# Input chunks and weight places of the linear layers moved apart in SBUF

## What was changed

Each chunk of `h_hi` begins 2 elements (8 bytes) further from the one before it than its 512 elements, each of `h_lo` 8 elements (32 bytes) further. The places of `w_hi` are 4 elements (16 bytes) further apart than their 1024, those of `w_lo` 16 elements (64 bytes), and the first of `w_lo` begins 2 elements (8 bytes) into its tile. Each of the four tiles is 64 elements longer, so all tiles behind them move up by multiples of 256 bytes. The four weight tiles that lie in `h_hi` and `h_lo` at the end remain contiguous. The instructions and their order are the same.

```diff
+H_HI_GAP, H_LO_GAP, H_SIZE = 2, 8, 4160
+W_HI_GAP, W_LO_GAP, W_LO_START, W_SIZE = 4, 16, 2, 3136
...
+def stepped(tensor, start, count, size, gap):
+
+    return tensor[:, start:start + count * (size + gap)].rearrange("p (k n) -> p k n", n=size + gap)[:, :, 0:size]
...
-        h_hi = sb(whole, "h_hi", [P, KC, T], F32R)
-        h_lo = sb(whole, "h_lo", [P, KC, T], F32R)
+        h_hi_all = sb(whole, "h_hi", [P, H_SIZE], F32R)
+        h_lo_all = sb(whole, "h_lo", [P, H_SIZE], F32R)
+        h_hi, h_lo = stepped(h_hi_all, 0, KC, T, H_HI_GAP), stepped(h_lo_all, 0, KC, T, H_LO_GAP)
...
-        w_hi = sb(whole, "w_hi", [P, KEPT, SLOT], F32R)
-        w_lo = sb(whole, "w_lo", [P, KEPT, SLOT], F32R)
+        w_hi_all = sb(whole, "w_hi", [P, W_SIZE], F32R)
+        w_lo_all = sb(whole, "w_lo", [P, W_SIZE], F32R)
+        w_hi, w_lo = stepped(w_hi_all, 0, KEPT, SLOT, W_HI_GAP), stepped(w_lo_all, W_LO_START, KEPT, SLOT, W_LO_GAP)
...
-                return tuple(h[:, at:at + 2, :].rearrange("p k n -> p (k n)") for h in (h_hi, h_lo)), W["down2"] - 1 if m < DOWN2_KEPT else t - DOWN2_KEPT
+                return tuple(h[:, at * T:(at + 2) * T] for h in (h_hi_all, h_lo_all)), W["down2"] - 1 if m < DOWN2_KEPT else t - DOWN2_KEPT
```

## What the kernel has to compute

```python
z = h @ w_in[l]                                   # first block: q, k, v, gate and conv inputs
x = x + mod_l[2] * _mix_out(att, z, ...)          # ... @ w_out
gate, up = jnp.split(h @ w_up, 2, axis=-1)        # _conv_ffn, 1024 -> 2 x 2816
return (jax.nn.silu(gate) * up) @ w_down          # 2816 -> 1024
...
proj = h @ w_in[l]                                # second block
merged = sigmoid(g_att) * y_att + sigmoid(g_conv) * y_conv
x = x + rms_norm(merged @ w_out[l], norm_mix_post[l])
u = causal_dwconv(h @ w_up[l], conv_ffn_w[l])     # 1024 -> 2 x 2816
x = x + rms_norm((gelu(g) * a) @ w_down[l], norm_ffn_post[l])
```

## Where the time went without the edit

| What | Value |
|---|---|
| Measured time, median of 3 | 1345.18 us |
| Span of the profiled execution | 1344.0 us |
| TensorE matmul, busy | 1328.5 us (99%) |
| TensorE weight load, busy | 1105.3 us (82%) |
| VectorE, busy | 826.2 us (61%) |
| ScalarE, busy | 628.5 us (47%) |
| Granted TensorE clock in the 40 slices | 9 tenths or more in each |

### Its profile

One profiled execution on the slowest core, in us unless ns is written; L12 is line 12 of the kernel. 1 busy time (PEld: TensorE's weight loads), 2 busy tenths in 40 slices (PEclk: granted clock), 3 DMA queues, 4 the chain that ended last, 5 costly groups with the idle time before them and its releaser, 6 DMA issues.

```text
span 1344.0 us, 17461 instructions
## 1 busy us (share of the span) xinstructions
PE 1328.5 (99%) x6892; PEld 1105.3 (82%) x6892; DVE 826.2 (61%) x1171; ACT 628.5 (47%) x911; POOL 54.6 (4%) x73
## 2 busy tenths in 40 slices
PE   9999999999999999999999999999999999999998
PEld 7787877888888888889988778788898888888886
DVE  5679875685554443334535544444877866666897
ACT  6646768453333333223424555333734333434764
POOL 0000000000001111111000000000000500000000
PEclk9999999999999999999999999999999999999999
DMA  9834412323357677776232212233604625333764
GB/s 375 312 124 149 147 49 86 136 95 141 141 188 190 176 191 178 197 187 170 90 110 66 76 63 71 71 95 116 197 17 168 263 94 141 110 97 115 220 205 139
DMA packets 55152, 193.46 MB, mean 144 GB/s; under 512 B 6368, under 2 KB 8672, under 8 KB 53664
## 3 DMA queue, kind: packets, MB, share of 16 engines
q1 hardware_dynamic: 46448, 156.04, 34.8%
q0 software_dynamic: 8624, 36.31, 10.8%
HBM read 184.46 MB, written 28.05 MB: 158 GB/s over the span
## 4 chain that ended last, share of the span: by engine, by line
PE 92%; DVE 4%; ACT 2%; issue 1%; DMA 0%; SPq 0%; DVEq 0%; ACTq 0%
PE banks L681 25%; PE banks L685 25%; PE banks L682 25%; PE banks L1438 3%; PE banks L1437 3%; PE banks L1436 3%; PE banks L1002 1%; PE banks L845 1%; PE banks L856 1%; PE banks L985 1%; PE banks L848 1%; PE banks L1257 1%; PE banks L1293 1%; DVE w_lo L2079 1%; PE banks L973 1%
## 5 line engine op out<-in xcount | busy, mean ns | idle before, releaser
L681 PE MATMUL banks<-h_hi,w_hi 128*128 128x512 f32 (+1 forms) x1248 | 469.7, 378 | 1.0 <-DVE w_lo L2079 0.5
L682 PE MATMUL banks<-h_hi,w_lo 128*128 128x512 f32 (+1 forms) x1248 | 465.2, 374 | 0.0
L685 PE MATMUL banks<-h_lo,w_hi 128*128 128x512 f32 (+1 forms) x1248 | 460.4, 375 | 0.8 <-DVE h_lo L2433 0.2
L2079 DVE TENSOR_TENSOR w_lo<-raw_w,w_hi 128x1024 fp32r<-128x1024 f32 (+2 forms) x215 | 252.4, 1180 | 238.5 <-ACT w_hi L1474 238.3
L1474 ACT ACTIVATE w_hi<-raw_w 128x1024 fp32r<-128x1024 f32 (+2 forms) x215 | 214.6, 1003 | 193.2 <-PE banks L685 168.7
L681 PEld LDWEIGHTS banks<-h_hi,w_hi 128*128 128x128 f32 x1248 | 234.8, 188 | 47.7 <-issue 6.1
L682 PEld LDWEIGHTS banks<-h_hi,w_lo 128*128 128x128 f32 x1248 | 235.0, 188 | 40.5
L685 PEld LDWEIGHTS banks<-h_lo,w_hi 128*128 128x128 f32 x1248 | 231.4, 188 | 44.9 <-DVE h_lo L2433 1.7
L681 PE MATMUL banks<-a_hi,w_hi 128*128 128x512 f32 (+1 forms) x198 | 72.5, 366 | 0.0
L682 PE MATMUL banks<-a_hi,w_lo 128*128 128x512 f32 (+1 forms) x198 | 72.3, 365 | 0.0
L685 PE MATMUL banks<-a_lo,w_hi 128*128 128x512 f32 (+1 forms) x198 | 72.3, 365 | 0.0
(11 more groups left out here) (353 smaller groups left out, 1911.6 us busy)
## 6 DMA issues: line engine op xcount, KB each, us to landing
raw_w<-in_w_ffn_up SPq DMA_DIRECT2D x44, 512.0 KB, 4.4
raw_w<-in_w_up SPq DMA_DIRECT2D x44, 512.0 KB, 4.0
down_sums<-in_w_down POOLq DMA_DIRECT2D x40, 512.0 KB, 5.3
raw_w<-down_sums SPq DMA_DIRECT2D x25, 512.0 KB, 4.2
raw_w<-in_ada_rows SPq DMA_DIRECT2D x24, 512.0 KB, 4.1
early<-in_ada_turned SPq DMA_DIRECT2D x8, 1024.0 KB, 17.9
raw_w<-in_w_gates SPq DMA_DIRECT2D x16, 512.0 KB, 3.2
raw_w<-in_w_ffn_down SPq DMA_DIRECT2D x16, 448.0 KB, 4.1
```

Source lines behind the costliest of these rows:

```text
L681: e.matmul(dst, lhs_hi, rhs_hi, start=first, stop=False)
L682: e.matmul(dst, lhs_lo, rhs_hi, start=False, stop=False)
L685: return e.matmul(dst, lhs_hi, rhs_lo, start=False, stop=last)
L2079: e.tensor_tensor(lo[:, 0:n], raw[:, i % RAW, 0:n], hi[:, 0:n].bitcast(F32), ALU.subtract).then_inc(s_lo, 1)
```

## Forecast, written ahead of the run

The prediction took TensorE to bound the kernel and summed change of pace times 3216 matmuls reading h: 0 us likeliest, 39 us won or 10 us lost otherwise. It forecast 1345 us, range 1328 to 1352 us.

## On the chip

Run time went up by 1.5%.

The changed kernel took 1365.52 us (median of 4 runs, 1365.44 to 1365.62) beside 1345.11 us for the kernel before: a ratio of 1.015, with a 95% interval of 1.0136 to 1.0165. It is 20.4 us slower.

The account below looks back on a forecast made before the run.

Parts of the forecast that it names:

- what bounds the kernel, and that only TensorE's pace counts: Whole kernel: TensorE busy 1328.5 of 1344.0 us; ScalarE and VectorE copies don't reach the end; sum is pace change times matmuls.
- a fixed cost of starting a matmul, which stays: Matmuls reading h: the roughly 12 ns beyond columns stays whatever the places, so 0 us change in the likeliest case.
- some 12 ns per matmul that aren't columns: 512-column matmuls: 214 ns for columns against a pace of 0.225 to 0.227 us leaves about 12 ns to win.
- a collision of the input's reads with those of the weights: 3216 matmuls reading h: if the 12 ns were this and vanished, 39 us less, 1306 us; chance of faster 0.37.
- The comparison that looked like a test: Matmuls reading a, elsewhere in memory, take the same 389 ns as those reading h: no sign that pace depends on place.
- a cost common to all chunks: Chunks before lie whole multiples of 512 elements apart, so the profile rows can't exclude such a cost; no size of its own.
- The rival: Matmuls reading h: 8-byte starts break read alignment, 3 ns on each of 3216, 10 us, 1355 us; chance of slower 0.21.
- three forms that read h alone: Count of affected matmuls: three forms of 1072 that read h, 3216 in all, multiplied by the change of pace.

## Review

### Why the prediction was wrong

**The cause.** The change takes away the common remainder to 256 bytes that all inputs and weight blocks had. In the trace a weight load begins 2 to 4 ns after the start of the matmul before it and takes 188 of the 227 ns until the next one, so TensorE reads the next weight block while it streams the input. How the two reads lie against each other in memory sets how soon the next matmul can start: 226.7 ns after the last one in the kernel before, about 232 ns on average after the change. Some 4170 matmuls of 512 columns at 4.6 to 5.3 ns more make 20.7 us, beside 20.4 us measured. With the weights' places moved apart by 256 bytes instead, the kernel took 1345.36 us, as before; with all chunks and places moved together by 64 bytes it took 1350.24 us, and there the linears whose input and weights had both moved ran at 226.7 ns, while those whose weights alone had moved ran at 233.3 ns. Starts 8 bytes off cost as well, in the old relation too: with all four tiles moved together by 8 bytes the kernel took 1362.80 us.

**Right: what bounds the kernel, and that only TensorE's pace counts.** The prediction said that TensorE never waits in these linears, so copies on ScalarE and VectorE don't reach the end and the sum is pace times matmuls. Busy time of TensorE rose by 20.4 us, those of VectorE and ScalarE by 0.3 and 0.5 us, and a weight load took 188 ns before and after.

**The step that failed: "a fixed cost of starting a matmul, which stays", 0 us.** The prediction found some 12 ns per matmul that aren't columns, suspected a collision of the input's reads with those of the weights, and took the cost for fixed. Measured by starts, the rest is 226.7 - 512/256 x (226.7 - 120.0) = 13.3 ns, 120.0 ns being the pace of 256 columns in the trace of the kernel before; the prediction's 12 ns came from modelled lengths and was near. It isn't fixed: with the weights 64 bytes out of their relation to the input it was 20.0 ns for 512 columns (233.3 ns), and between 12 and 28 ns after the change (starts 225 to 241 ns apart). That the places of the two reads bear on it was the right suspicion, on the wrong side: the kernel before had the better of the relations that were run, and the change lost it.

**The comparison that looked like a test and wasn't one.** The prediction read that a (the hidden values of the first feed-forward layer), "a tile elsewhere in memory", has the same 389 ns as h, as a sign that places don't matter. Both tiles begin 128 bytes beyond a multiple of 256, and so does every float32r tile there, by the starts that the allocation gives them. The tile was elsewhere, but not in what counts. The prediction did say that its rows can't exclude a cost common to all chunks. The starts of the tiles and chunks, modulo powers of two, would have shown that no row could test it.

**The rival was priced too low in both factors.** Slower was told as 3 ns on the 3216 matmuls that read h, 10 us. Measured were 5.0 ns on 3143 matmuls of h with w, 15.7 us, and another 5.0 us on matmuls that read the moved weights with other tiles (a, its counterpart a2 in the second block, and att and cnv, the outputs of attention and convolution there), or with h the other way round (w as the input). These the prediction left out, since it counted three forms that read h alone. With the weights' places alone changed, a's linears lost the same 5 ns, and the kernel took 1364.03 us. The reason given for the rival, 8-byte starts, is a part of it: all four tiles 8 bytes later, in the old relation, cost 17.5 us, but h's chunks 64 bytes apart, without any 8-byte start, cost 14.5 us.

**The two halves of the change don't add up.** With h's gaps alone the kernel took 1362.39 us, 17.1 us more; with the weights' alone, 18.7 us more; together 20.4. Either part alone takes most of the pace that the two together take. Which share of the whole is the 8-byte grid and which the lost relation can't be told apart from these runs.

**The two read ports.** The Trainium skill, page "SBUF — State Buffer", section "Who interferes with whom", gives TensorE two independent read ports, one for the moving operand and one for weight loads, and says that it never waits on anyone. This case's traces don't bear the independence out in time: a's linears ran at 226.7 and 233.3 ns with the same instructions, where the weights alone had moved by 64 bytes, and here the measurement decides. The Trainium skill, page "SBUF — State Buffer", section "Operand start alignment", asks for a start at a multiple of the element size alone, and says that this is about legality, not speed; the 17.5 us for starts 8 bytes later agree with that reservation.

**What stays open.** Which part of the memory is behind it isn't shown, nor that the two reads collide: nothing in the trace names a wait. That the loss belongs to the input's read against the weights' is shown by a's linears, whose inputs lay as before. The grid that a start must keep, in the old relation, lies above 8 and at or below 64 bytes; nothing between was run by itself. With all four tiles 8 bytes later, the first of the two 5632-wide linears ran at 233.3 ns and the second at 231.1 ns, at the same starts modulo 256 bytes: what else sets the pace there isn't known. Whether 128 bytes out of relation is as good as 256 wasn't isolated, since each chunk's loss passes to its neighbours.

### What to carry to other kernels

Before judging a change of places on a kernel in which TensorE streams without idle time, write down the starts of inputs and weights modulo 256 bytes: where they all agree and the matmuls have 512 columns, leave them, and pad by multiples of 256 bytes, which cost nothing here (1345.36 us). Take the pace from the distance between starts, over two dozen matmuls, and not from the lengths; one ns there was 4 us here. And a comparison of two tiles says something on placement only if their remainders differ.

### What the runs showed that was not expected

The relation that is worse for 512 columns is better for 256. In the kernel before, and in the run with all four tiles 64 bytes later, a's linear ends in halves of 256 columns; the timelines of TensorE there, 18 matmuls apart, before:

```profile
627.73 0.28 PE L682 MATMUL banks<-a_hi,w_lo 128*128 128x256 f32 x1
...
629.89 0.28 PE L682 MATMUL banks<-a_hi,w_lo 128*128 128x256 f32 x1
```

and with input and weights 64 bytes out of their relation:

```profile
629.91 0.28 PE L691 MATMUL banks<-a_hi,w_lo 128*128 128x256 f32 x1
...
631.95 0.28 PE L691 MATMUL banks<-a_hi,w_lo 128*128 128x256 f32 x1
```

That is 2.16 us or 120.0 ns each, and 2.04 us or 113.3 ns each. At 512 columns the same 64 bytes cost 6.7 ns, at 256 they give 6.7 ns back; at the full clock of 2.4 GHz, which was granted in both stretches, 6.7 ns are 16 cycles. In the old relation a column costs (226.7 - 120.0) / 256 = 0.417 ns, which is one such cycle. With one cycle for each column taken off (512 or 256), 512 columns leave 32 cycles in the old relation and 48 in the other, 256 columns leave 32 and 16. So the part of a matmul that isn't columns moved in steps of 16 cycles there; with the change itself all values from 225 to 241 ns occur.
